# Two token mixers on eight cores: the value projections of the first chunks placed ahead of an f32 partition sum

### What is the reference?

```python
h = rmsnorm(x, g_pre) * (1.0 + scale[:, None, :]) + shift[:, None, :]   # scale, shift, gate from silu(c) @ w_ada
gu, gv, gg, rq, rk, rv, rg = split(h @ w_in)                             # 7 groups of 512 columns
# gMLP: u * (tril(W_s) LN(v) + b) within chunks of 128 positions, times silu(gg)
# retention, chunkwise: o = mask*(q k^T) v + q state ; state = state * decay + k^T v ; GroupNorm(o) * silu(rg)
y = rmsnorm(concat(y_gmlp, y_ret) @ w_out, g_post)
return x + gate[:, None, :] * y                                          # x: 16 x 2048 x 1024, f32
```

### What was edited?

rv of chunk 0 goes to another bank (`p4`) and is done on TensorE right behind q and k; rv of chunks 1 and 2, the transposed q and k, the scores and the state of chunk 0 follow, and only then come the partition sum and what depends on it. VectorE takes the matching order. ScalarE scales x of chunk 0 ahead of the square of chunk 1. In the third and fourth step, the transpose of x of chunk 3 is moved up on TensorE, ScalarE does the square of chunk 4 behind the copies and the LayerNorm of chunk 3 first, GpSimd does the GroupNorm of chunk 2 ahead of the rotation of chunk 3, and VectorE spreads the small scalings of the squares (`rt`) over the step.

```diff
-        b_v = lambda c: (p2, pq0, p5)[c] if c < N0 else p5
+        b_v = lambda c: (p4, p2, pq0)[c] if c < N0 else p5
...
# GpSimd
             rs(4)
-            rs(5)
             for s in range(N0, G - 1):
                 g, c = s - 1, s - LO
                 lnr_(s)
+                if s == N0:
+                    rs(5)
                 ln(s)
-                if s + 3 < G:
-                    rs(s + 3)
-                rot(s)
-                gnr_(g)
+                if s == N0:
+                    gnr_(g)
+                    rot(s)
+                    rs(6)
+                else:
+                    if s + 3 < G:
+                        rs(s + 3)
+                    rot(s)
+                    gnr_(g)
...
# TensorE
-            first_q0k0()
+            e.wait_ge(d_["w_rv"], 32)
+            e.wait_ge(s_["dve_gs"], 16)
+            project(b_v(0), 0, O_RV, "pe_v")
             e.wait_ge(s_["dve_rot"], 1)
-            e.wait_ge(d_["w_rv"], 32)
-            project(b_v(0), 0, O_RV, "pe_v")
+            project(b_v(1), 1, O_RV, "pe_v")
+            qk_transpose(0)
             e.wait_ge(s_["dve_rot"], 2)
-            project(b_v(1), 1, O_RV, "pe_v")
-            e.wait_ge(s_["dve_s4"], 1)
-            e.matmul(p7[:, 16:24], lhsT=ones_f[:], rhs=qk0[:], start=True, stop=True).then_inc(s_["pe_s4"], 1)
-            qk_transpose(0)
-            e.wait_ge(s_["dve_rot"], 3)
             project(b_v(2), 2, O_RV, "pe_v")
             scores(0)
             kv(0)
-            e.wait_ge(s_["dve_vp"], 1)
+            first_q0k0()
+            e.wait_ge(s_["dve_msk"], 1)
+            qk_transpose(1)
+            e.wait_ge(s_["dve_vp"], 2)
             e.wait_ge(d_["w_gv"], 32)
             project(b_gv(0), 0, O_GV, "pe_gv")
+            e.wait_ge(s_["dve_s4"], 1)
+            e.matmul(p7[:, 16:24], lhsT=ones_f[:], rhs=qk0[:], start=True, stop=True).then_inc(s_["pe_s4"], 1)
+            scores(1)
             o_(0)
-            qk_transpose(1)
-            e.wait_ge(s_["dve_vp"], 2)
+            e.wait_ge(s_["dve_rot"], 3)
             project(b_gv(1), 1, O_GV, "pe_gv")
-            scores(1)
...
             project(b_gg(1), 1, O_GG, "pe_gg")
+            e.wait_ge(s_["dve_T"], 2)
+            x_transpose(3)
...
             project(b_u(1), 1, O_GU, "pe_u")
-            e.wait_ge(s_["dve_T"], 2)
-            x_transpose(3)
             mix(1)
...
# ScalarE
             def qkT_(g):
                 e.wait_ge(s_["pe_qkT"], min(g, NQ) + 1)
-                if g >= 1:
+                if g == 1:
+                    e.wait_ge(s_["pe_sc"], 1)
+                elif g > 1:
                     e.wait_ge(s_["pe_o"], g)
...
             sq(0)
+            xs(0)
             sq(1)
-            xs(0)
...
             yT_(0)
-            sq(4)
             yT_(1)
             qkT_(2)
+            sq(4)
             xs(4)
             sq(5)
             for s in range(N0, G - 1):
                 g, c = s - 1, s - LO
+                if s == N0:
+                    vh_(s)
                 if s + 2 < G:
                     xs(s + 2)
...
-                vh_(s)
+                if s > N0:
+                    vh_(s)
...
# VectorE: the write of the first score is taken out of mask(0) as first_scores(0)
             rot_sin(1)
-            (U, qk0: read the partition sum)
             rot_cos(2)
             rot_sin(2)
-            (s4)
             vp_(0)
             vp_(1)
             vp_(2)
             e.wait_ge(s_["dve_ws"], 1)
             mask(0)
             state(0)
+            (U, qk0: read the partition sum)
+            (s4)
+            first_scores(0)
             gv_stats(0)
...
             ug_yg(2)
-            rt(4)
-            rt(5)
...
                 mask(g)
+                if s == N0:
+                    rt(4)
...
                 vp_(s)
-                if s + 3 < G:
+                if s == N0:
+                    rt(5)
+                elif s + 3 < G:
                     rt(s + 3)
...
                 if s + 1 < XT:
                     hT_half(s + 1)
+                if s == N0:
+                    rt(6)
```

More of the change, by code:

```diff
@@ L1026, in mask, with first_scores @@
                                 op=ALU.mult).then_inc(s_["dve_msk"], 1)
[L1027 to L1030, removed]
+                if n == 0 and g > 0:
+                    first_scores(g)
+            def first_scores(g):
+                e.wait_ge(s_["dve_msk"], g + 1)
+                e.wait_ge(s_["dve_s4"], 2)
+                e.tensor_copy(out=msT[0:1, ::128], in_=s4[0:1, :, g // NCH]).then_inc(s_["dve_ms"], 1)
             def state(g):
@@ L1145, in _ @@
             rot_sin(1)
[L1146 to L1149, removed]
             rot_cos(2)
             rot_sin(2)
-            e.wait_ge(s_["pe_s4"], 1)
-            e.tensor_tensor(out=s4[:], in0=p7[:, 16:24].rearrange("p (h b) -> p h b", b=NB),
-                            in1=cpk[:, C_GI:C_GI + 4].unsqueeze(2).to_broadcast([128, 4, NB]), op=ALU.mult).then_inc(s_["dve_s4"], 1)
             vp_(0)
@@ L1160, in _ @@
             state(0)
+            e.wait_ge(s_["pe_q0"], 1)
+            e.tensor_copy(out=U[:], in_=p7[:, 0:8]).then_inc(s_["dve_q0"], 1)
+            e.wait_ge(s_["dve_q0"], 1)
+            e.tensor_tensor(out=qk0[:], in0=p7[:, 8:16], in1=U[:], op=ALU.mult).then_inc(s_["dve_s4"], 1)
+            e.wait_ge(s_["pe_s4"], 1)
+            e.tensor_tensor(out=s4[:], in0=p7[:, 16:24].rearrange("p (h b) -> p h b", b=NB),
+                            in1=cpk[:, C_GI:C_GI + 4].unsqueeze(2).to_broadcast([128, 4, NB]), op=ALU.mult).then_inc(s_["dve_s4"], 1)
+            first_scores(0)
             gv_stats(0)
```

### What does the profiler show before the change?

The page is one execution under the profiler, slowest core; times in us unless marked ns, Lnnn a source line. Parts: engine busy times, 40 slices in busy tenths (PEclk is TensorE's granted clock), DMA queues, the critical chain, the costliest instruction groups (busy, mean ns, idle before and its releaser), DMA issues.

```text
span 614.8 us, 12964 instructions; the slowest of 8 cores (611.1 to 614.8 us)
## 1 busy us (share of the span) xinstructions
PE 567.9 (92%) x3284; PEld 283.0 (46%) x3284; DVE 433.4 (71%) x1251; ACT 366.6 (60%) x828; POOL 304.0 (49%) x472
## 2 busy tenths in 40 slices
PE   0466998999999999999999999999999999999995
PEld 0323644544444444444444444444444444444442
DVE  2499545867789666966696776866686669777656
ACT  1621167674677676676667666767666666765343
POOL 2130672545455555655555455555565555544441
PEclk9977799999999999999999999999999999999999
DMA  7999999745556565466666656656555673443204
GB/s 147 280 227 197 161 191 217 216 119 150 129 144 154 97 138 153 132 154 154 156 139 140 159 131 144 123 141 144 141 138 151 154 155 105 120 120 103 70 18 172
DMA packets 105000, 90.47 MB, mean 147 GB/s; under 512 B 87648, under 2 KB 88032, under 8 KB 104672
## 3 DMA queue, kind: packets, MB, share of 16 engines
q1 hardware_dynamic: 101520, 77.05, 49.3%
q0 software_dynamic: 3408, 12.58, 12.9%
HBM read 64.19 MB, written 16.78 MB: 132 GB/s over the span
## 4 chain that ended last, share of the span: by engine, by line
PE 79%; DMA 6%; DVE 4%; issue 4%; ACT 3%; POOL 2%; SPq 1%; DVEq 0%; POOLq 0%; ACTq 0%
PE pr L435 24%; PE pq L435 16%; PE p L435 16%; PE pq L502 15%; DMA stage<-w_ada 3%; DMA xf<-x 2%; PE pr L460 1%; PE p L534 1%; PE p L480 1%; PE p L482 1%; PE p L489 1%; PE p L467 1%; DMA qkT<-qk 1%; SPq L206 1%; DVE w_out_sb L1120 1%
## 5 line engine op out<-in xcount | busy, mean ns | idle before, releaser
L435 PE MATMUL pr<-w_in_sb,hT 128*128 128x512 bf16 x736 | 170.9, 382 | 0.4 <-ACT vh L791 0.4
L435 PE MATMUL p<-w_in_sb,hT 128*128 128x512 bf16 x504 | 118.9, 379 | 0.0
L435 PE MATMUL pq<-w_in_sb,hT 128*128 128x512 bf16 x504 | 114.9, 380 | 0.0
L435 PEld LDWEIGHTS pr<-w_in_sb,hT 128*128 128x128 bf16 x736 | 71.9, 98 | 87.7 <-issue 7.5
L1066 DVE TENSOR_TENSOR tmpz<-pq,gp 128x512 f32<-128x512 f32 x58 | 39.8, 689 | 93.1 <-ACT junk L825 93.0
L502 PE MATMUL pq<-w_out_sb,yT 128*128 128x512 bf16 x464 | 105.0, 379 | 0.0
L770 ACT ACTIVATE hT<-hT,shT,gsT 128x128 bf16<-128x128 bf16 x200 | 79.6, 493 | 0.0
L791 ACT ACTIVATE vh<-pr,lnb,lnr 128x128 f32<-128x128 f32 x120 | 45.1, 457 | 50.6 <-POOL lnb L317 50.6
L435 PEld LDWEIGHTS pq<-w_in_sb,hT 128*128 128x128 bf16 x504 | 48.3, 98 | 52.8 <-issue 1.3
L825 ACT ACTIVATE junk<-pq 128x512 bf16<-128x512 f32 x58 | 34.7, 598 | 62.9 <-PE pq L502 62.7
L502 PEld LDWEIGHTS pq<-w_out_sb,yT 128*128 128x128 bf16 x464 | 45.3, 98 | 54.9 <-issue 1.1
(11 more groups left out here) (170 smaller groups left out, 857.3 us busy)
## 6 DMA issues: line engine op xcount, KB each, us to landing
xf<-x SPq DMA_DIRECT2D x32, 512.0 KB, 5.2
xb<-x SPq DMA_DIRECT2D x29, 512.0 KB, 3.5
out<-xb SPq DMA_DIRECT2D x29, 512.0 KB, 5.4
w_in_sb<-w_in POOLq DMA_DIRECT2D x10, 512.0 KB, 25.0
stage<-w_ada POOLq DMA_DIRECT2D x8, 512.0 KB, 14.3
stage<-w_gate POOLq DMA_DIRECT2D x2, 1024.0 KB, 26.0
xb<-w_qk SPq DMA_DIRECT2D x3, 512.0 KB, 20.9
gp<-w_qk SPq DMA_DIRECT2D x2, 512.0 KB, 31.0
```

Of the source, the lines that this page charges most:

```text
L435: ins = e.matmul(ps, lhsT=hT[c % 3][:, k, :], rhs=w_in[:, group, k, :], start=(k == 0), stop=(k == 7))
```

### How long did it take before?

| | us |
|---|---|
| time, median of 3 runs (616.38 to 619.09) | 617.1 |
| time of the profiled execution | 616.41 |
| its span, slowest of 8 cores (core 7) | 614.8 |
| TensorE busy | 567.9 (92%) |
| VectorE busy | 433.4 (71%) |
| ScalarE busy | 366.6 (60%) |
| GpSimd busy | 304.0 (49%) |
| TensorE busy from 141 to 600 us, of 459 | 457.5 |
| TensorE busy from 58 to 66 us, of 8 | 7.84 |
| TensorE busy from 119 to 125 us, of 6 | 4.92 |

### What happened to the run time?

The kernel needs nearly the same time, 0.5% more.

The changed kernel takes 620.46 us, median of 11 runs (lowest 619.08), beside 617.28 us for the kernel before, timed with it. The ratio is 1.005, 95% interval 1.0036 to 1.0063: half a per cent slower, 2.2 to 3.9 us by the interval, where 612.6 us was forecast. Some executions, 637 to 721 us long, had one die or both at a lower clock and are left out of all ratios here. The profiled execution after took 619.08 us; its slowest core is core 1, with a span of 617.5 us.

A forecast was written before the change was run, and what follows sets the result against it. TensorE was taken to bound the kernel, gapless from 141 us, so only earlier savings count. 3.5 (sum at full clock) - 0.5 (correction) + 2.0 (two waits) - 0.5 (modulation) = 4.5 us off 617.1: 612.6 us, range 609.5 to 616.5.

The forecast's parts named there:

- It is busy without a gap from 141 us on, so only what lies ahead counts: TensorE from 141 us to the end: no gaps, so only time saved ahead of 141 us reaches the end.
- The clock rises near 63 us, and the sum then runs in half its time, 3.5 us saved: TensorE, 58 to 121 us: wide rv products raise the clock, so the 6.96 us partition sum runs in about half.
- The rv weights have to be there by 58.7 us: Start of rv of the first chunks: condition for the 3.5 us saving, with no time of its own in the sum.
- My strongest way to the other side: From 58 us: late rv weights, TensorE idle, half clock through the sum, three slow rv groups cost 3 us: 620.5 us.
- 0.5 us off for the correction of the first scores: First scores: their correction now stands behind the sum and ahead of the statistics, costing 0.5 us of the gain.
- Two waits gone in the third and fourth step, 2.0 us, less 0.5 for the modulation of chunk 3: TensorE's waits for the mask (0.90) and the qkT copy (1.08) go; VectorE's later modulation of chunk 3 costs 0.5.

### Why was the prediction wrong?

**The main cause.** The partition sum (the 16 f32 products that sum a row over the partitions) went from a place where it covered what other engines did to one behind a chain that TensorE waits for. Before, it ran from 57.6 us on while the rv weights landed and VectorE and GpSimd rotated q and k of chunk 0, and ScalarE had scaled x of chunk 3 before TensorE asked it for a copy. In the changed kernel all this stands ahead of the sum: it starts at 67.5 us, 9.9 later, while the stretch behind it, from its end to the retention product of chunk 1, became only 5.4 us shorter (17.4 to 12.0). TensorE is idle for 5.43 us from the last product of q and k to that retention product, and was for 1.65 us before: 3.8 us, beside the 4.05 us lost up to there. With the sum put back in front of rv and nothing else altered, the loss was gone (ratio to the kernel before 1.0001). The forecast had no term for this. It moved rv, the transposed q and k, the scores and the state of chunk 0 ahead of the sum as if they could start at once, and of all that they wait for it named only the rv weights. The wait that ends last is that for ScalarE's copy of q and k of chunk 0, up to 2.9 us (2.9 and 2.8 on two cores, under 0.9 on the six whose first rv products ran at half clock and so ended later), because ScalarE first scales x of chunk 3, whose factor GpSimd computes behind two rotations: with that copy alone moved ahead of the scaling, the time fell from 620.46 to 618.26 us.

**"It is busy without a gap from 141 us on, so only what lies ahead counts": right.** 457.27 of 459 us busy after, 457.48 before.

**"The clock rises near 63 us, and the sum then runs in half its time, 3.5 us saved": this step failed, in three ways.**
The price was read from one core. The sum took 6.96 us on the slowest core of the kernel before, but over the eight it took 3.85 to 6.96, median 5.69; three of them had no more than 0.7 us to gain against the 3.69 of full clock. 2.0 us was the most that the median core could gain, and in another execution, of a kernel with the same program up to there, the median was 4.33 us, 0.6 to gain. The Trainium skill, "TensorE: Matmul & The Clock Gate", section "What's actually happening", states that the transition varies from run to run of a kernel; here it varies between cores of one execution.
Then, the clock did rise, but it did not last through the sum. On core 1 of the changed kernel it was up between 57 and 58 us, before the first rv product at 58.31, and with 2.9 us of waiting ahead of the sum it was at 0.50 for all 6.93 us of it. The median over the cores was 5.08 us, 0.6 less than before, and that is less than the sum differs from one execution to another.
And it falls during the sum without any gap, too: with the copy moved ahead, core 2 was busy from 58.5 us on, and the clock fell at 67 us, 2.4 us into the sum. So the f32 products of two columns occupied the engine and still did not hold its clock. The kernel before had shown a part of it: on core 7 they ran 7 us at 0.50, and it rose only behind the start of the rv products. I drew from that only that rv brings the clock up, and not that it may fall in the sum. The same section states that the throttled state is the default and activity releases it. The trace agrees with the rise, which came on core 1 behind the products of q and k; the fall on core 2 came with the engine busy for 2.40 of the 2.40 us before it.

**"The rv weights have to be there by 58.7 us": I named the condition and gave it no term in the sum.** TensorE waited 1.14 to 3.59 us for them on the eight cores. By itself this costs nothing: with rv computed from weights already there, and nothing else altered, the kernel took 621.16 us. It counts once the copy is out of the way: both waits removed, 614.67 us, 3.6 less than with the copy alone moved. My strongest way to the other side was that these weights land late, TensorE idles, the clock stays at half through the sum and three slow rv groups cost 3 us, 620.5 us in all. The idle time came, and half clock in the sum on some cores. Three slow groups did not: on six cores the first took 2.57 to 3.57 us, on two 1.89, and the third 1.89 on all. What held the sum back beside them was the wait for the copy, which I had not looked for. That 620.5 is near the measured 620.46 is luck: 617.1 and 3 make 620.1, and with the 0.5 for the correction and the 1.5 won in the third and fourth step its own terms give 619.1.

**"0.5 us off for the correction of the first scores": right in size.** TensorE waits 0.25 to 0.45 us for it, where the kernel before had no wait.

**"Two waits gone in the third and fourth step, 2.0 us, less 0.5 for the modulation of chunk 3": right in direction, and within what was timed.** Both waits, 0.90 and 1.08 us, are gone, and the wait for the modulation grew from 0.60 to 1.0 or 1.15. What was missed is a new wait of 0.89 us for the mask of chunk 3 in the fourth step, and, the other way, a wait of 0.52 us for the copy of qkT in the third step that went too. The traces give 0.85 us for the part where 1.5 was forecast; alone in the kernel before it was timed at 1.5 us faster (0.8 to 2.2).

The forecast was 3.5 - 0.5 + 1.5 = 4.5 us faster; it came out as 4.05 lost early and 0.85 won late, 3.2 us slower.

**What stays open.** How much of the 5.8 us between the changed kernel and the one with both waits removed is idle time and how much is clock is only split by the marks (3.0 us of start, 2.3 of length in the pair that differs in one copy); no kernel was run in which the clock alone differed. Why the clock falls during the sum, and whether the wait ahead of it takes it down, is not shown: the cores that waited 2.8 to 2.9 us took 5.94 to 6.93 us for the sum and those that waited under 0.2 took 3.69 to 4.90, but on some of these the clock fell inside the sum as well. The sum put back in front kept the new orders of the other engines and of TensorE behind it, and there 0.85 us won late met 1.4 us lost ahead of the retention product of chunk 1, part of it a wait of 1.2 us for the mask of chunk 0. And the kernel with both waits removed computes rv with other weights; whether the weights can be loaded early enough for the real one was not tried.

### What carries over to other kernels?

Before an operation is moved behind others, list for each of those what it waits for on every engine, in program order: a small item of an in-order engine (here the scaling of x of chunk 3) costs nothing while something covers it, and the whole wait once the cover has been moved away. A stretch that is slow by the clock is to be read on all cores before it gets a price; the slowest core shows the largest figure. When two waits stand in a row, removing the first one alone says nothing about it: here taking the wait for the weights away brought nothing alone, and 3.6 us once the wait for the copy was gone.

### What did the runs show of the hardware?

- The granted clock fell from 1.00 to 0.50 while TensorE was busy without a gap with f32 products of 128x2 (on core 2 of the kernel with the copy moved ahead, at 67 us, 2.4 us after the sum had begun at 1.00). 32 instructions took 3.69 us at 1.00 and 6.96 at 0.50.
- Within one execution of the kernel before, the same sum took 3.85 us on one core and 6.96 on three others. Between two executions, of kernels with the same program up to there, its median over the cores was 5.69 and 4.33 us.
